# Weight blocks kept as bf16 in DRAM by one group of tiles and read back by the next

## The chip, the cores and the metric

The program runs on all 8 cores of one Trainium2 chip. Every core runs the same instructions on its own data, and no core talks to another. The metric is the time of one execution on the device, in microseconds (us), of the slowest core.

On a core, TensorE (PE in the rows) multiplies matrices, VectorE (DVE), ScalarE (ACT) and GpSimd (POOL) work element by element, and SyncE (SP) issues DMAs. Weights stand in HBM as float32. A DMA that GpSimd issues converts them to bf16 on the way to SBUF.

## The reference

One step of a hybrid decoder layer with D = 2048 for 4 prompts of 2048 rows and 128 samples of 8 rows:

```
h    = rms_norm(x) ; proj = h @ w_in                       # w_in   2048 x 9248
gate = chunk MLP of the first 4096 columns of proj          # u and v, 128-row chunks
ssd  = Mamba-2 scan of the other columns (z, x, B, C, dt)
x    = x + rms_norm(concat(gate, ssd) @ w_out)              # w_out  4096 x 2048
up   = rms_norm(x) @ w_up ; causal conv over rows           # w_up   2048 x 11264
x    = x + rms_norm((gelu(g) * u) @ w_down)                 # w_down 5632 x 2048
```

Outputs are the rows of x and the states of the scan and of the convolutions.

## The kernel before

Each core has 7 row tiles of 128 rows that only bring the scan's state forward ("lite"), 9 prompt tiles and one tile with 16 samples. They are worked off in groups: two lite groups (4 and 3 tiles), then three full groups, here called the first, the second and the last: 4, 4 and 2 tiles. A full group runs through these stages, with a barrier of all engines and all DMAs behind each:

- phase0: norm and transpose of the tiles, no weights
- gate: 8 blocks of w_in (four for v, four for u)
- SSD: 11 blocks of w_in (four for z, six for x, B, C, one small for dt), then the scan tile by tile, in which GpSimd also computes
- wout: 8 blocks of w_out, then a norm
- up: 22 blocks of w_up, each loaded by two DMAs
- down: 16 blocks of w_down, then a norm

All weights are read from HBM once per group. A block is at most 128 x 8192 bf16 (2 MiB in SBUF, 4 MiB of float32 in HBM; a block of w_down has 1.375 MiB). Its source is cut into rows of 512 columns (w_in) or 256 columns (the others), so 2 KiB or 1 KiB at a time.

The class WS streams the blocks. `plan` writes down the whole sequence of blocks ahead of time. Two slots of 128 x 8192 bf16 (`wslot`, channels b0 and b1) stay for the whole program. A stage may add extra slots (`wx`, x0 to x3) where SBUF has room: three in gate, none in SSD, four in wout, four in up, three or four in down. `get` is called where the program needs a block: it first issues loads ahead into every slot whose last block is used up, up to 8 blocks ahead and over the stage's end only into the two lasting slots; then it returns the block. `end_phase` issues what fits for the next stage.

The order of the work is the order of the calls. The class Sched keeps, for each tensor, the regions that were read and written, and makes an instruction wait for every earlier one that overlaps (a reader for the writers, a writer for both). A region is a range of partitions and of bytes in a partition; for a tensor in DRAM the first dimension stands for the partition. Each DMA channel has a semaphore. GpSimd issues every weight load, in program order, and waits in place for what an issue needs. `S.barrier` makes every engine wait for the last instruction of each engine and the last DMA of each channel.

Of the kernel before, what the change touches and what calls it, by code (L numbers as in the profile page):

```python
# [6 lines left out]
BF16 = mybir.dt.bfloat16  # L7
# [8 lines left out]
NMAIN = 9  # L16
NEG = -30000.0
PENG = "pool"


def _esz(dt):
# [303 lines left out]
def build(dbg_stop=10 ** 9):  # L325
    K = KB()
    nc = K.nc
# [32 lines left out]
    o_fconv_s = K.outp("o_fconv_s", [128, 88, 32])  # L360
    o_cv_s = K.outp("o_cv_s", [128, 16, 128])
    xmid = nc.dram_tensor("xmid_scr", [(NMAIN + 1) * 128, D], F32, kind="Internal").ap()

    NSLOT = 2
    import contextlib

    with contextlib.ExitStack() as es:
# [76 lines left out]
        class WS:  # L444
            def __init__(self):
                self.seq = []
                self.seq_phase = []
                self.plan_ph = 0
                self.exec_ph = 0
                self.issued = 0  # L450
                self.pos = 0
                self.slots = [(wslot[i], "b%d" % i) for i in range(NSLOT)]
                self.extras = []
                self.last = {}
                self.assigned = {}

            def plan_phase(self):
                self.plan_ph += 1

            def plan(self, d):  # L460
                self.seq.append(d)
                self.seq_phase.append(self.plan_ph)

            def begin_phase(self, extras=()):
                self.exec_ph += 1
                self.extras = [(t, "x%d" % i) for i, t in enumerate(extras)]
# [10 lines left out]
            def _issue(self, j):  # L477
                d = self.seq[j]
                cands = list(self.slots)
                if self.seq_phase[j] == self.exec_ph:  # L480
                    cands += self.extras
                best = None
                for (t, nm) in cands:
                    lb = self.last.get(nm, -1)
                    if lb < self.pos and (best is None or lb < best[2]):
                        best = (t, nm, lb)
                if best is None:
                    return False
                slot, nm, _ = best
                self.last[nm] = j  # L490
                self.assigned[j] = slot
                off = 0
                for pi, (wd, c0, ncols, nk, r0) in enumerate(d):
                    dst = slot[:, off:off + nk * ncols].rearrange("p (k n) -> p k n", k=nk)
                    src = wd[r0:r0 + nk * 128, c0:c0 + ncols].rearrange("(k p) n -> p k n", p=128)
                    K.dma(dst, src, "w%s_%d" % (nm, pi), eng="pool")
                    off += nk * ncols
                return True

            def get(self, d):  # L500
                i = self.pos
                assert self.seq[i] == d, (i, self.seq[i], d)
                assert self.seq_phase[i] == self.exec_ph, (i, self.seq_phase[i], self.exec_ph)
                while self.issued <= i:
                    ok = self._issue(self.issued)
                    assert ok
                    self.issued += 1
                while self.issued < len(self.seq) and self.issued - i <= 8:
                    if not self._issue(self.issued):
                        break  # L510
                    self.issued += 1
                self.pos += 1
                slot = self.assigned.pop(i)
                views = []
                off = 0
                for (wd, c0, ncols, nk, r0) in d:
                    views.append(slot[:, off:off + nk * ncols].rearrange("p (k n) -> p k n", k=nk))
                    off += nk * ncols
                return views

        ws = WS()
# [5 lines left out]
        def D_in(c0, n):  # L527
            return [(w_in, c0, n, 16, 0)]

        def plan_lite():  # L530
            ws.plan_phase()
            for b in range(5):
                ws.plan(D_in(6144 + 512 * b, 512))
            ws.plan(D_in(9216, 32))

        def plan_full():
            ws.plan_phase()
            for b in range(4):
                ws.plan(D_in(2048 + 512 * b, 512))
            for b in range(4):  # L540
                ws.plan(D_in(512 * b, 512))
            ws.plan_phase()
            for b in range(4):
                ws.plan(D_in(4096 + 512 * b, 512))
            for b in range(6):
                ws.plan(D_in(6144 + 512 * b, 512))
            ws.plan(D_in(9216, 32))
            ws.plan_phase()
            for b in range(8):
                ws.plan([(w_out, 256 * b, 256, 32, 0)])  # L550
            ws.plan_phase()
            for b in range(22):
                ws.plan([(w_up, 256 * b, 256, 16, 0), (w_up, DFF + 256 * b, 256, 16, 0)])
            ws.plan_phase()
            for b in range(8):
                for kh in range(2):
                    ws.plan([(w_down, 256 * b, 256, 22, kh * 22 * 128)])
# [12 lines left out]
        for g in lite_groups:  # L570
            plan_lite()
        for g in full_groups:
            plan_full()
# [140 lines left out]
        def ssd_tile(i, t, full, L, pending=None):  # L714
# [12 lines left out]
            def b3(v):  # L727
                return mk(v, [(1, 32), (0, 64)])

            xdt, xdtd = L["xdt"], L["xdtd"]  # L730
            K.tt(xdt[:, :].rearrange("p (h q) -> p h q", q=64), xs3, b3(dt), ALU.mult, eng=PENG)
            K.tt(xdtd[:, :].rearrange("p (h q) -> p h q", q=64), xdt[:, :].rearrange("p (h q) -> p h q", q=64),
                 b3(dte), ALU.mult, eng=PENG)
            tc0 = i * 128
# [73 lines left out]
            def epilogue():  # L808
                    tmp = L["tmp"]
                    K.tt(tmp[:, :].rearrange("p (h q) -> p h q", q=64), xs3, b3(dsk), ALU.mult, eng=PENG)  # L810
                    K.tt(ysb[:, :], ysb[:, :], tmp[:, :], ALU.add, eng=PENG)
                    K.tt(ysb[:, :], ysb[:, :], L["sz"][:, i, :], ALU.mult, eng=PENG)
                    ssq4 = sm[:, 7, i, 0:4]
# [558 lines left out]
```

How the kernel before makes its waits and increments, by code:

```python
        def run(e, engobj):  # L193
            waited = {}
            for o in self.ops[e]:
                for d in o.deps.values():
                    if d.is_dma:
                        sem = sem_chan[d.chan]
                        val = d.sigval
                        if d.chan == "const":
                            val = 16 * self.chan_count["const"]
                        key = "c" + d.chan
                    else:
                        sem = sem_eng[d.eng]
                        val = d.sigval
                        key = "e" + d.eng
                    if val <= 0:
                        continue
                    if waited.get(key, 0) < val:
                        engobj.wait_ge(sem, val)
                        waited[key] = val
                if o.fn is None:
                    continue
                ins = o.fn(engobj)
                if o.is_dma:
                    ins.then_inc(sem_chan[o.chan], 16)
                elif o.signal:
                    ins.then_inc(sem_eng[e], 1)
```

## Time and profile before

| | us |
|---|---|
| median of 2 runs | 4117.16 (4109.32 to 4125.01) |
| the profiled execution | 4128.32 |
| its span on the slowest core, core 5 | 4126.3 |
| first full group in the trace | 343 to 1634 |
| second full group | 1634 to 2919 |
| last full group (two tiles) | 2919 to 4126 |

Times in the rows count from the start of the span. A stretch is named by the work in it: the second group's gate stage begins at 1664, its SSD projection at 1814, wout at 2186, down at 2698; in the last group gate begins at 2940, SSD at 3081, wout at 3492, up at 3642 and down at 3959.

### The profile page before, as it was taken

What the parts mean: (1) busy time and instruction counts of PE and PEld (TensorE: products, weight loads), DVE (VectorE), ACT (ScalarE), POOL (GpSimd) and SP (SyncE); (2) the same over time, 40 slices, a digit from 0 to 9 for tenths busy, and PEclk for the clock granted to TensorE, in tenths of its full rate; (3) what the DMA queues carried; (4) which work ended last, traced back from release to release, by engine and by line L of the source; (5) the groups of instructions that cost most, each with busy time, mean ns of one, the idle gap of its engine ahead of it and who ended that gap; (6) DMA issues with size and microseconds to landing.
All of it is one profiled execution on the core that took longest, in us unless ns stands there. A gap on an engine that the chain in (4) does not pass through costs nothing.

```text
span 4126.3 us, 48829 instructions; the slowest of 8 cores (4051.3 to 4126.3 us)
## 1 busy us (share of the span) xinstructions
PE 2707.3 (66%) x16714; PEld 1633.6 (40%) x16714; DVE 1738.1 (42%) x3706; ACT 905.6 (22%) x1973; POOL 608.3 (15%) x341
## 2 busy tenths in 40 slices
PE   4564787448499983789437489987366433556655
PEld 2242343137244573334116344467143202444544
DVE  4664227630577402226660267710324754066620
ACT  1223212320222101412331222201231222021100
POOL 0302001440111110000351011110000103011110
PEclk9786998569699996899558799999688656778878
DMA  7584876049799997958109699999879464999999
GB/s 131 69 130 102 115 109 84 0 52 122 148 146 146 139 144 177 152 79 127 21 0 133 133 134 144 148 140 127 204 134 146 100 244 72 152 155 146 152 145 163
DMA packets 666723, 512.29 MB, mean 124 GB/s; under 512 B 17136, under 2 KB 652272, under 8 KB 652656
## 3 DMA queue, kind: packets, MB, share of 16 engines
q0 software_dynamic: 649488, 392.84, 75.8%
q1 hardware_dynamic: 16992, 116.33, 7.9%
q8 instruction: 137, 2.24, 0.2%
q14 instruction: 106, 0.87, 0.1%
HBM read 858.92 MB, written 43.05 MB: 219 GB/s over the span
## 4 chain that ended last, share of the span: by engine, by line
PE 46%; DMA 20%; issue 12%; DVE 11%; ACT 6%; POOL 4%; another core or an unknown queue 1%; DVEq 0%; ACTq 0%; SPq 0%; POOLq 0%
PE psum_f L269 43%; DMA t_wslot<-w_in 5%; DMA t_wx<-w_down 3%; DMA t_wslot<-w_out 2%; DMA t_wslot<-w_up 2%; DMA t_wslot<-w_down 2%; PE psum_b L272 2%; DVE t_St L292 1%; DVE t_rhsU L292 1%; PE psum_b L269 1%; DVE t_acc L307 1%; DMA t_wx<-w_in 1%; POOL t_ysb L292 1%; DMA t_sj<-sstT 1%
## 5 line engine op out<-in xcount | busy, mean ns | idle before, releaser
L269 PE MATMUL psum_f<-t_hT,t_wx 128*128 128x512 bf16 (+2 forms) x3456 | 667.6, 356 | 80.7 <-DMA t_wx<-w_up 40.4
L269 PE MATMUL psum_f<-t_hT,t_wslot 128*128 128x512 bf16 (+2 forms) x3328 | 648.9, 358 | 87.6 <-DMA t_wslot<-w_in 33.4
L269 PEld LDWEIGHTS psum_f<-t_hT,t_wx 128*128 128x128 bf16 x3456 | 347.8, 102 | 388.4 <-issue 95.6
L269 PEld LDWEIGHTS psum_f<-t_hT,t_wslot 128*128 128x128 bf16 x3328 | 335.4, 102 | 380.5 <-issue 105.8
L307 DVE SCALAR_TENSOR_TENSOR t_fa<-t_fr,t_fcw,t_fa 128x512 f32<-128x512 f32 (+1 forms) x528 | 301.0, 611 | 0.0
L269 PE MATMUL psum_f<-t_wslot,t_hT 128*128 128x512 bf16 (+1 forms) x1120 | 229.6, 367 | 68.0 <-DMA t_wslot<-w_in 23.7
L307 DVE SCALAR_TENSOR_TENSOR t_p5y<-t_fo,t_small,t_nfo_sb 128x2048 f32<-128x2048 f32 x10 | 23.5, 2349 | 556.4 <-DMA t_nfo_sb<-nfo 548.9
L269 PE MATMUL psum_f<-t_wx,t_actT 128*128 128x256 bf16 x1672 | 203.2, 287 | 52.7 <-DMA t_wx<-w_down 52.7
L307 DVE SCALAR_TENSOR_TENSOR t_p3m<-t_mo,t_small,t_nmo_sb 128x2048 f32<-128x2048 f32 x10 | 23.5, 2352 | 449.1 <-DMA t_nmo_sb<-nmo 440.6
L269 PEld LDWEIGHTS psum_f<-t_wx,t_actT 128*128 128x128 bf16 x1672 | 171.2, 103 | 83.4 <-issue 56.0
L307 DVE SCALAR_TENSOR_TENSOR t_acc<-t_raw,t_scw,t_acc 128x512 f32<-128x512 f32 (+2 forms) x336 | 195.2, 634 | 0.0
L322 POOL DMA_DIRECT2D t_wslot<-w_in x49 | 56.1, 1145 | 936.4 <-PE psum_f L269 653.7
L322 POOL DMA_DIRECT2D t_wx<-w_up x84 | 95.9, 1149 | 580.6 <-issue 298.1
L272 PE MATMUL psum_b<-t_identb,t_p0xs 128*128 128x128 bf16 x272 | 31.7, 309 | 227.9 <-DVE t_p0xs L300 227.9
L269 PEld LDWEIGHTS psum_f<-t_wslot,t_hT 128*128 128x128 bf16 x1120 | 101.7, 102 | 195.2 <-issue 93.0
L269 PE MATMUL psum_f<-t_wx,t_mixT 128*128 128x256 bf16 x1280 | 151.0, 283 | 38.2 <-DMA t_wx<-w_out 38.2
L269 PE MATMUL psum_f<-t_wslot,t_mixT 128*128 128x256 bf16 x1280 | 149.1, 282 | 40.3 <-DMA t_wslot<-w_out 24.6
L315 ACT COPY t_fr<-psum_f 128x512 f32<-128x512 f32 (+1 forms) x264 | 124.6, 472 | 220.9 <-PE psum_f L269 220.5
L269 PE MATMUL psum_f<-t_rhsU,t_onesb 128*128 128x512 bf16 x160 | 78.2, 589 | 142.2 <-DVE t_rhsU L292 139.5
L269 PE MATMUL psum_f<-t_wslot,t_actT 128*128 128x256 bf16 x1144 | 138.5, 286 | 47.9 <-DMA t_wslot<-w_down 35.7
L289 ACT ACTIVATE t_fgg<-t_fa 128x512 f32<-128x512 f32 (+1 forms) x132 | 73.9, 560 | 426.7 <-DVE t_fa L307 426.6
L269 PEld LDWEIGHTS psum_f<-t_wx,t_mixT 128*128 128x128 bf16 x1280 | 129.5, 102 | 59.4 <-issue 39.9
(179 smaller groups left out, 3601.6 us busy)
## 6 DMA issues: line engine op xcount, KB each, us to landing
t_wslot<-w_in POOLq DMA_DIRECT2D x46, 2048.0 KB, 16.9
t_wx<-w_up POOLq DMA_DIRECT2D x84, 1024.0 KB, 50.2
t_wslot<-w_up POOLq DMA_DIRECT2D x48, 1024.0 KB, 50.2
t_wx<-w_down POOLq DMA_DIRECT2D x28, 1408.0 KB, 37.7
t_wx<-w_in POOLq DMA_DIRECT2D x18, 2048.0 KB, 42.5
t_wslot<-w_down POOLq DMA_DIRECT2D x20, 1408.0 KB, 41.4
t_wslot<-w_out POOLq DMA_DIRECT2D x12, 2048.0 KB, 28.9
t_wx<-w_out POOLq DMA_DIRECT2D x12, 2048.0 KB, 42.3
```

The costliest lines, as they stand in the source:

```text
L269: return self.S.add("pe", lambda e: e.matmul(out, lhsT, rhs, start=start, stop=stop), rd, [out])
L272: return self.S.add("pe", lambda e: e.transpose(out, in_, ident), [in_, ident], [out])
L289: return self.S.add("act", lambda e: e.activation(out, in_, func, **kw), rd, wr)
L292: return self.S.add(eng, lambda e: e.tensor_tensor(out, a, b, op), [a, b], [out])
L307: return self.S.add(eng, lambda e: e.scalar_tensor_tensor(out, a, s, b, op0, op1), rd, [out])
L315: return self.S.add("act", lambda e: e.copy(out, a), [a], [out])
L322: return self.S.add(eng, lambda e: e.dma_start(out=out, in_=in_), [in_], [out], chan=chan)
```

## The change

A scratch tensor `wscr` of 65 blocks is laid out in DRAM as bf16, one block of 128 x 8192 behind the other, so each partition's row of 16 KiB is contiguous. The second full group (number 3, with the lite groups counted) loads its weights as before, and at each `get` outside the up stage it also issues a DMA that writes the block from its slot into `wscr`. The last full group (number 4) loads these blocks from `wscr` by one plain DMA per block, without conversion, in place of the strided float32 load. The up stage (`gph == 3`) and the groups before stay as they are. All of these DMAs are issued by GpSimd.

```diff
+    wscr = nc.dram_tensor("wscr", [65, 128, 8192], BF16, kind="Internal").ap()
...
             def plan(self, d):
                 self.seq.append(d)
                 self.seq_phase.append(self.plan_ph)
+                self.meta.append((self.gid, self.gph, self.gblk))
+                self.gblk += 1
+
+            def scratch_mode(self, j):
+                gid, gph, gblk = self.meta[j]
+                if not USE_WSCR or gph == 3 or gid < 3:
+                    return None, gblk
+                if gid == 3:
+                    return "store", gblk
+                if gid == 4:
+                    return "load", gblk
+                return None, gblk
...
                 slot, nm, _ = best
                 self.last[nm] = j
-                self.assigned[j] = slot
+                self.assigned[j] = (slot, nm)
+                mode, gblk = self.scratch_mode(j)
+                if mode == "load":
+                    used = sum(nk * ncols for (wd, c0, ncols, nk, r0) in d)
+                    K.dma(slot[:, 0:used], wscr[gblk, :, 0:used], "w%s_0" % nm, eng="pool")
+                    return True
...
                     self.issued += 1
                 self.pos += 1
-                slot = self.assigned.pop(i)
+                slot, nm = self.assigned.pop(i)
+                mode, gblk = self.scratch_mode(i)
+                if mode == "store":
+                    used = sum(nk * ncols for (wd, c0, ncols, nk, r0) in d)
+                    K.dma(wscr[gblk, :, 0:used], slot[:, 0:used], "wst_%s" % nm, eng="pool")
```

The order of the instructions on TensorE, VectorE, ScalarE and SyncE stays the same. On GpSimd it changes at the weight DMAs. The rows below are GpSimd's, with what each newly waits for (ch_ is a DMA channel: ch_wb0_0 the load into the first lasting slot, ch_wst_b0 the store out of it; eng_pe is TensorE); a wait that an earlier row already has isn't named again.

The end of the second group's SSD projection, where there are two slots, before:

```order
L322 DMA t1_wslot0<-w_in 128x16x512 [waits ch_wb0_0,eng_pe]
L322 DMA t2_wslot1<-w_in 128x16x512 [waits ch_wb1_0,eng_pe]
L322 DMA t1_wslot0<-w_in 128x16x32 [waits ch_wb0_0,eng_pe]
L322 DMA t2_wslot1<-w_out 128x32x256 [waits ch_wb1_0,eng_pe]
L292 TENSOR_TENSOR t210_xdt<-t189_xs,t208_sm 128x2048 [waits eng_dve]
```

And now:

```order
L323 DMA t1_wslot0<-w_in 128x16x512 [waits ch_wst_b0,eng_pe]
L323 DMA wscr<-t2_wslot1 128x8192 [waits ch_wb1_0]
L323 DMA t2_wslot1<-w_in 128x16x512 [waits ch_wst_b1,eng_pe]
L323 DMA wscr<-t1_wslot0 128x8192 [waits ch_wb0_0]
L323 DMA t1_wslot0<-w_in 128x16x32 [waits ch_wst_b0,eng_pe]
L323 DMA wscr<-t2_wslot1 128x8192 [waits ch_wb1_0]
L323 DMA t2_wslot1<-w_out 128x32x256 [waits ch_wst_b1,eng_pe]
L323 DMA wscr<-t1_wslot0 128x512 [waits ch_wb0_0]
L293 TENSOR_TENSOR t210_xdt<-t189_xs,t208_sm 128x2048 [waits eng_dve]
```

Between two loads stands a store now, and each load waits for the store out of its slot beside TensorE.

The end of the second group's down stage, before (t1_wslot0<-w_in is the last group's first block):

```order
L322 DMA t251_wx2<-w_down 128x22x256 [waits ch_wx2_0,eng_pe]
L322 DMA t249_wx0<-w_down 128x22x256 [waits ch_wx0_0,eng_pe]
L322 DMA t2_wslot1<-w_down 128x22x256 [waits ch_wb1_0,eng_pe]
L322 DMA t1_wslot0<-w_in 128x16x512 [waits ch_wb0_0,eng_pe]
L322 DMA t2_wslot1<-w_in 128x16x512 [waits ch_wb1_0,eng_pe]
```

And now:

```order
L323 DMA t249_wx0<-w_down 128x22x256 [waits ch_wst_x0,eng_pe]
L323 DMA wscr<-t2_wslot1 128x5632 [waits ch_wb1_0]
L323 DMA t2_wslot1<-w_down 128x22x256 [waits ch_wst_b1,eng_pe]
L323 DMA wscr<-t1_wslot0 128x5632 [waits ch_wb0_0]
L323 DMA t1_wslot0<-wscr 128x8192 [waits ch_wst_b0,eng_pe]
L323 DMA wscr<-t250_wx1 128x5632 [waits ch_wx1_0,ch_wb0_0]
L323 DMA wscr<-t251_wx2 128x5632 [waits ch_wx2_0,ch_wst_x1]
L323 DMA wscr<-t249_wx0 128x5632 [waits ch_wx0_0,ch_wst_x2]
L323 DMA wscr<-t2_wslot1 128x5632 [waits ch_wb1_0,ch_wst_x0]
L323 DMA t2_wslot1<-wscr 128x8192 [waits ch_wst_b1,eng_pe]
```

The last group's first two blocks come from `wscr`, with four stores between them, each of which waits for the one before, and the first of them for the reload.

The end of the last group's down stage, before:

```order
L322 DMA t354_wx3<-w_down 128x22x256 [waits ch_wx3_0,eng_pe]
L322 DMA t353_wx2<-w_down 128x22x256 [waits ch_wx2_0,eng_pe]
L322 DMA t2_wslot1<-w_down 128x22x256 [waits ch_wb1_0,eng_pe]
L322 DMA t1_wslot0<-w_down 128x22x256 [waits ch_wb0_0,eng_pe]
L322 DMA t351_wx0<-w_down 128x22x256 [waits ch_wx0_0,eng_pe]
```

And now:

```order
L323 DMA t354_wx3<-wscr 128x5632 [waits ch_wx3_0,eng_pe]
L323 DMA t353_wx2<-wscr 128x5632 [waits ch_wx2_0,eng_pe]
L323 DMA t2_wslot1<-wscr 128x5632 [waits ch_wb1_0,eng_pe]
L323 DMA t1_wslot0<-wscr 128x5632 [waits ch_wb0_0,eng_pe]
L323 DMA t351_wx0<-wscr 128x5632 [waits ch_wx0_0,eng_pe]
```

Order and waits are the same; the source is another, and a row of a partition is one run.

## Rows read from the trace of the kernel before

**Rows 1.** The page: the span, and the DMA queues (packets, MB, share of 16 engines).

```profile
span 4126.3 us, 48829 instructions; the slowest of 8 cores (4051.3 to 4126.3 us)
...
q0 software_dynamic: 649488, 392.84, 75.8%
q1 hardware_dynamic: 16992, 116.33, 7.9%
```

**Rows 2.** Stretches (length, busy us per engine, granted clock, DMA share, GB/s).

```profile
1664.00:1814.00 150.00, 123.46 (x593) 56.07 (x594) 36.76 (x91) 45.98 (x95) 9.14 (x8) 0.93 0.80 127
1814.00:1969.00 155.00, 146.46 (x729) 67.26 (x728) 68.76 (x154) 36.34 (x63) 10.76 (x10) 0.99 0.74 110
2186.00:2324.00 138.00, 115.91 (x1024) 101.70 (x1022) 0.00 (x0) 12.33 (x33) 14.63 (x10) 0.92 1.03 123
2698.00:2885.00 187.00, 159.20 (x1408) 139.75 (x1408) 0.00 (x0) 11.92 (x32) 21.08 (x16) 0.93 1.07 131
...
3642.00:3943.00 301.00, 196.72 (x1408) 153.76 (x1408) 201.86 (x895) 57.41 (x215) 48.38 (x42) 0.82 1.26 151
```

**Rows 3.** Chain of waits, second group: start, us, what (a DMA: issue to landing).

```profile
1829.90 16.17 DMA t_wslot<-w_in
...
1953.47 6.91 PE psum_f L269 x32
...
2257.75 4.92 another core or an unknown queue
...
2307.99 15.52 DMA t_wslot<-w_up
...
2868.38 16.37 DMA t_wslot<-w_in
```

**Rows 4.** Chain of waits, last group.

```profile
3062.33 17.74 DMA t_wslot<-w_in
...
3470.81 20.71 DMA t_wslot<-w_out
...
3962.97 37.14 DMA t_wx<-w_down
...
4062.05 39.25 DMA t_wx<-w_down
```

**Rows 5.** DMA issues: what, queue, count, KB each, median us to landing.

```profile
t_sj<-sstT SPq DMA_DIRECT2D x16, 1024.0 KB, 5.4
o_sst_s<-t_sj SPq DMA_DIRECT2D x16, 1024.0 KB, 3.9
xmid_scr<-t_p3m SPq DMA_DIRECT2D x10, 1024.0 KB, 4.4
```

**Rows 6.** TensorE by shape, last group's SSD, wout, down: busy, mean ns | idle before.

```profile
L269 PE MATMUL psum_f<-t_wslot,t_hT 128*128 128x512 bf16 x128 | 32.4, 418 | 23.2 <-DMA t_wslot<-w_in 16.6 <-DVE t_raw L316 6.6
L269 PE MATMUL psum_f<-t_hT,t_wslot 128*128 128x256 bf16 x44 | 6.6, 326 | 3.9 <-DMA t_wslot<-w_in 3.9
...
L269 PE MATMUL psum_f<-t_wx,t_mixT 128*128 128x256 bf16 x256 | 34.0, 302 | 26.4 <-DMA t_wx<-w_out 26.4
L269 PE MATMUL psum_f<-t_wslot,t_mixT 128*128 128x256 bf16 x256 | 33.1, 298 | 19.2 <-issue 15.2 <-DMA t_wslot<-w_out 3.5 <-ACT t_mo L315 0.6
...
L269 PE MATMUL psum_f<-t_wx,t_actT 128*128 128x256 bf16 x440 | 63.5, 317 | 38.5 <-DMA t_wx<-w_down 38.5
L269 PE MATMUL psum_f<-t_wslot,t_actT 128*128 128x256 bf16 x264 | 34.6, 299 | 28.5 <-DMA t_wslot<-w_down 28.5
```

**Rows 7.** TensorE in order of time, last group: start, us, what [idle before].

```profile
2967.74 8.53 PE L269 MATMUL psum_f<-t_wx,t_hT 128*128 128x512 bf16 x32 [12.06 <-DMA t_wx<-w_in]
2981.66 8.40 PE L269 MATMUL psum_f<-t_wx,t_hT 128*128 128x512 bf16 x32 [5.39 <-DMA t_wx<-w_in]
...
3541.75 7.15 PE L269 MATMUL psum_f<-t_wx,t_mixT 128*128 128x256 bf16 x64 [2.09 <-DMA t_wx<-w_out]
...
4080.02 4.96 PE L269 MATMUL psum_f<-t_wslot,t_actT 128*128 128x256 bf16 x44 [1.02 <-DMA t_wslot<-w_down]
```

More of the change, by code:

```diff
@@ L18 @@
 PENG = "pool"
+USE_WSCR = True
 def _esz(dt):
@@ L455, in __init__, with plan_group @@
                 self.assigned = {}
+                self.meta = []
+                self.gid = -1
+                self.gblk = 0
+                self.gph = 0
+            def plan_group(self):
+                self.gid += 1
+                self.gblk = 0
+                self.gph = -1
             def plan_phase(self):
                 self.plan_ph += 1
+                self.gph += 1
             def plan(self, d):
@@ L530, in plan_lite @@
         def plan_lite():
+            ws.plan_group()
             ws.plan_phase()
@@ L536, in plan_full @@
         def plan_full():
+            ws.plan_group()
             ws.plan_phase()
```

## The prediction

> **What bounds the kernel now.** Read first the page: the span is 4126.3 us, and the GpSimd queue (q0), which carries only the weights, occupies the 16 DMA engines for 75.8% of it [rows 1]. That share says that the weight stream may be the limit, not where. So read next the table of stretches [rows 2]: in the second group (four row tiles) TensorE is busy 123 of 150 us in the gate stage, 146 of 155 in the projection of the SSD stage, 116 of 138 in wout and 159 of 187 in down. Its weights come just in time. The last group has two tiles, so half the matmul work for the same weights: there TensorE waits for DMA in nearly every block [rows 6, 7]. Its up stage is the extreme, 301 us with TensorE busy 197 [rows 2], and the change leaves it alone. Then the chain of waits [rows 3, 4], which gives the durations of single transfers.
>
> **Prices.** A 2 MiB block of w_in (4 MiB of float32 read): back to back 13.9 us, the distance between two TensorE starts that both waited for such a load (2967.74 and 2981.66) [rows 7]; alone 16.2 us [rows 3]. So a load issued only after the one before has landed pays 2.3 us of hand-over. w_down: 11 landings from 4000.11 to 4101.30, 9.2 us each [rows 4]. w_out: four loads from 2186 to 2262.7, 19.2 us each [rows 3]; I take 16, between this and w_in's 13.9 for the same bytes.
>
> No row has a store of a bf16 block or its reload. The nearest are float32 transfers of 1 MiB in long rows on the other queue: a store lands in 3.9 us, a load in 5.4 [rows 5], and that queue moved 116.33 MB in 7.9% of 4126.3 us, 2.94 us per MiB [rows 1]. I take 2.94: a 2 MiB store moves in 5.9 us and lands in 6.9 when nothing is ahead of it; a down block (1.375 MiB) moves in 4.0 and lands in 5.0; a 2 MiB reload moves in 5.9, alone 8.3. Bounds for the 2 MiB store: 3.2 us (2.3 of the 3.9 is hand-over) and 8.8 us (4.4 us [rows 5] for each MiB, all of it moving). For the reload: 5.9 and 10.8 (5.4 for each MiB).
>
> The Trainium skill (DMA: Bandwidth & Descriptors, "Anatomy of one DMA") gives a DMA about 2.0 us plus bytes over 436 GB/s, and says that most of the fixed part is waiting until the last byte is confirmed, longest in HBM; this speaks against a chain of stores. For a 1 MiB store it gives 4.4 us, where the row has 3.9 [rows 5]. With its 4.8 us of moving for 2 MiB the sum below would be an estimated 4111 us.
>
> **What the change adds, in the second group.** 43 stores are put into POOL's queue, each behind the loads issued at that point. A store waits until its block has landed and, since the scheduler takes all blocks of wscr for one region, until the store before has landed. Nothing computes with a store, but behind it on POOL stand the next loads, and a load into a slot now waits for the store out of that slot. All weight DMAs share one queue and land in order of issue. So the stream becomes rounds: load, store behind it, hand-over. What hid the loads, several of them in flight, is gone; what is late next is the weight for TensorE, or the barrier, which waits for every DMA.
>
> - Gate. The three extra loads land 51 us after the start (1.2 issue, 2.3, 3 x 13.9, and 5.9 for the stage's own two 1 MiB tables). Store 0: 57. Three rounds of 16.2 + 5.9 = 22.1: 123. Two stores alone, 6.9 each: 137. Two rounds with the prefetch of the next stage: 181. The stage now takes 150 [rows 2]: **+31**.
> - SSD projection, two slots only. The first load is issued after 15.9 us (1829.90) [rows 3]; the eighth lands after seven rounds more and 16.2, at 186.8, and its block takes TensorE 15.5 (from 1953.47 to the end of the stretch) [rows 3]: 202 instead of 155 [rows 2]: **+47**. In the scan behind it no weights are needed.
> - wout. The fourth extra load lands 77 us after the start [rows 3]; store 83; two rounds of 16 + 2.3 + 5.9: 131; four stores alone: 159; then w_up's first two loads 15.5 [rows 3], a store 5.9 and two more loads 15.5: 196, where the barrier now passes at 138 [rows 2, 3]: **+58**.
> - down. The third extra load lands 40 us after the start (as in the last group, 4000.11 [rows 4]); store 44; 11 rounds of 9.2 + 2.3 + 4.0: 214.5; a reload for the last group 8.3, four stores 20, a reload 8.3: 251 instead of 187 (2868.38 + 16.37) [rows 3]: **+64**.
>
> Together +200 us. The stores on this path add up to 34 times 2 MiB (8, 7, 8, and 16 of 0.69).
>
> **What it removes, in the last group.** Each of 43 loads reads half the bytes, in long rows.
> - Gate: the two waits of TensorE for t_wx, 12.06 and 5.39 [rows 7]: -17.4. The SSD stage starts 6.6 us late now because its prefetch lands 17.74 us after issue [rows 4, 6]; at 8.3 it lands before TensorE is done: -6.6.
> - SSD: 16.6 + 3.9 us of waits for w_in [rows 6], of which 2 stay since a reload (8.3) is a little longer than a block's matmuls: -18.5. Behind this VectorE sets the pace: nothing.
> - wout: its first load takes 20.71 us with everybody waiting [rows 4], then 8.3: -12.4. The other idle time, 26.4 + 3.5 + 0.6 [rows 6], goes, since 5.9 is under TensorE's 7.15 per block [rows 7]: -30. TensorE is busy 67.1 us [rows 6], 8.4 a block, where one behind a short pause takes 7.15; eight at 7.15, plus 3 for a slow first one, are 60: -7.
> - up: nothing; its loads stay.
> - down: 67.0 us idle [rows 6], of which 6 stay (the first reloads queue behind w_up's last loads): -61. Busy 98.1 [rows 6] for 16 blocks, then 16 x 4.96 [rows 7] plus 3: -16.
>
> Together -169 us. Sum: 200 - 169 = +31. Made against the profiled execution, 4128.3 us, this is 4159; that execution is 11 us over the median of 4117.16, so the forecast is **4148 us**: no change that counts. What a measurement can tell here is 2%, 82 us.
>
> **Rivals.**
> *The stores decide it* (slower). Every core stores while the core beside it loads and stores; if a 2 MiB store takes over 7.4 us of moving in the rounds (31 + 34 x 1.5 = 82), the second group loses more than the last can give back. For it: the same 1 MiB load takes 5.4 us in one row, and weight loads of the same bytes 13.9 or 19.2 depending on stage. Against: 3.9 for most stores [rows 5]. At 8.8 the loss is 299, the net +130: 4247 us. A reload at 10.8 has the same sign: wout and down would be DMA-bound again (86 and 119 us where 60 and 82 are reckoned), +63: 4211.
> *The stores hide* (faster). They move the other way than the loads, from SBUF to HBM. If each engine writes the store while it reads the next load, only the waits stay: at 2.6 us per 2 MiB or less the net is -82. For it: nothing in the trace has a store behind a load on q0. Against: a round makes the next load wait for the store, so there is little to overlap with but the load ahead. At 1.5 us the loss is 50, the net -119: 3998 us. The Trainium skill (DMA: Bandwidth & Descriptors, "Two DMAs through the same engine are not ordered") says that an engine's read and write sides are separate queues, which would make this overlap possible.
> *The reload is no faster* (the change doesn't do what it says). If HBM and not the conversion and the 1 or 2 KiB rows limits the loads, a reload of half the bytes still halves; only if the queue itself moved no more bytes per us than now would it cost 13.9: gain 0, net +200: 4317 us. Against: the other queue moves 2.94 us per MiB, q0 392.84 MB in 75.8% of the span, 8.3 per MiB written [rows 1].
>
> **How the numbers follow.** Within 2% (4035 to 4199): 0.65, the likeliest, 4148. Stores decide it or the reload is slow: 0.20, and no faster reload 0.03: slower 0.23. Stores hide: faster 0.12. With the bounds of the store alone the time runs from 4056 (3.2 us) to 4247 (8.8 us); I take 4055 to 4245, which leaves out the far rivals at both ends.
>
> **What will show it.** In the second group of the changed profile: wscr stores landing about 7 us after issue when alone and one load, one store in turn in POOL's queue; the four stages longer by about 31, 47, 58 and 64 us; barriers of wout and down ended by wscr or by loads behind it. In the last group: reloads alone about 8 us, TensorE without DMA waits in wout and down (about 60 and 82 us), up still about 300. HBM read falls and written rises by about 78 MB each. I am wrong if stores overlap the loads ahead (rounds of 16 to 18 us instead of 22), if a store or a reload takes 1.5 times its price, or if TensorE in the last group is slowed by something else than weights.

## The result, and the profile after

The changed kernel takes 1.0186 times the time of the kernel before, 95% interval 1.0125 to 1.0247: on the median of 4117.16 us that is 4194 us, 77 us slower. What counts here as a change is 2%, 82 us; the interval reaches past it, so whether this counts is not settled. Forecast were 4148 us, range 4055 to 4245, "within 2%" at 0.65. Seven of the twelve executions of the changed kernel had one die at a lower clock; ratio and profile leave these out.

From the page of the changed kernel, the span and the queues (packets, MB, share of 16 engines), against [rows 1]:

```profile
span 4182.0 us, 48838 instructions; the slowest of 8 cores (4153.0 to 4182.0 us)
...
q0 software_dynamic: 544256, 470.57, 69.8%
q1 hardware_dynamic: 16992, 116.33, 7.5%
...
HBM read 781.19 MB, written 120.78 MB: 216 GB/s over the span
```

GpSimd's queue now moves 470.57 MB instead of 392.84: 77.7 MB of stores came in, and as much was taken off HBM reads. Its share of the engines fell from 75.8% to 69.8%. So the change did what it says, the queue got less busy, and the kernel got slower.

Where the time went stands in the next table. A stage runs from its first TensorE instruction to the first of the next one (down: to the first VectorE instruction of the norm behind it); the figures are means over the eight cores of each profiled execution (mean span 4100.4 us before, 4167.4 after), so they differ by some us from the slowest core's stretches [rows 2]. All stages ahead of the second group are within 4 us of before.

| stage | before | after | difference | forecast |
|---|---|---|---|---|
| second group: gate | 148.3 | 180.5 | +32.2 | +31 |
| SSD projection | 168.5 | 222.0 | +53.5 | +47 |
| wout | 148.1 | 204.3 | +56.2 | +58 |
| down | 188.5 | 283.1 | **+94.6** | **+64** |
| last group: gate, to the first block of SSD | 138.8 | 115.7 | -23.1 | -24.0 |
| SSD projection | 156.0 | 135.2 | -20.9 | -18.5 |
| scan and wout's first load | 253.9 | 244.3 | -9.6 | -12.4 |
| wout | 131.2 | 91.2 | -39.9 | -37 |
| up | 315.1 | 311.0 | -4.1 | 0 |
| down | 155.3 | 85.1 | -70.1 | -77 |

With the small stages the second group is 235.9 us longer (forecast 200) and the last 165.6 shorter (169).

The stretches of the changed kernel that answer to [rows 2] (us, busy time of PE, PEld, DVE, ACT, POOL, granted clock, DMA share, GB/s): gate, SSD projection, wout and down of the second group, then up and down of the last:

```profile
1656.00:1838.00 182.00, 120.11 (x580) 55.38 (x590) 36.13 (x90) 45.95 (x95) 13.58 (x16) 0.87 0.90 197
1838.00:2046.00 208.00, 158.74 (x702) 70.39 (x717) 66.94 (x152) 35.27 (x59) 15.83 (x19) 0.87 0.81 179
2264.00:2454.00 190.00, 118.31 (x1024) 102.75 (x1024) 0.00 (x0) 11.91 (x32) 19.09 (x18) 0.81 0.94 177
2828.00:3110.00 282.00, 180.30 (x1408) 148.96 (x1408) 0.08 (x1) 12.08 (x33) 28.75 (x32) 0.80 0.83 169
3770.00:4074.00 304.00, 196.80 (x1408) 154.86 (x1408) 204.35 (x909) 58.02 (x219) 46.90 (x42) 0.83 1.22 153
4081.00:4161.00 80.00, 78.95 (x703) 69.57 (x701) 0.00 (x0) 6.12 (x17) 7.28 (x14) 0.97 0.69 254
```

The second group's down takes 282 us with TensorE busy for 180 and the DMA engines at 0.83: neither is full, which is the mark of a chain of waits. The last group's down is TensorE and nothing else, 78.95 of 80 us.

The chain of waits shows the rounds (start, us, what; a DMA from issue to landing): three rounds of the SSD projection, two stores of wout with no load ahead, two rounds of down and the two reloads behind them, then the last group's first reload of w_out, its wout and its down:

```profile
1878.21 20.73 DMA wscr<-t_wslot
1900.97 20.17 DMA wscr<-t_wslot
...
1992.95 20.72 DMA wscr<-t_wslot
...
2392.70 6.53 DMA wscr<-t_wx
2399.76 7.93 DMA wscr<-t_wx
...
2887.90 15.82 DMA wscr<-t_wx
...
3048.75 15.65 DMA wscr<-t_wslot
3065.02 9.14 DMA t_wslot<-wscr
...
3099.52 9.78 DMA t_wslot<-wscr
...
3649.76 9.91 DMA t_wslot<-wscr
3660.76 58.46 PE psum_f L270 x512
...
4080.51 79.45 PE psum_f L270 x704
```

Nothing computes with a store, yet the long links of the second group's chain are stores: each lands behind the load issued ahead of it, and the next pair is issued only then. In SSD five rounds lie between 1878.21 and 1992.95, 22.95 us each; in down nine between 2887.90 and 3048.75, 17.87 us each. Within such a round of down (GpSimd's DMAs issued between 2886 and 3048: count, KB each, median us from issue to landing), the load lands first and the store, issued 1.3 us behind it, 3.7 us later; 0.7 us after that the next load is issued:

```profile
wscr<-t_wx POOLq DMA_DIRECT2D x6, 1408.0 KB, 15.6
t_wx<-w_down POOLq DMA_DIRECT2D x6, 1408.0 KB, 13.2
t_wslot<-w_down POOLq DMA_DIRECT2D x4, 1408.0 KB, 13.4
```

GpSimd's waits between 2860 and 3065, within down (in all, times, longest):

```profile
POOL t_wslot L323 <- DMA wscr<-t_wslot: 98.9, 5, 32.1
POOL t_wx L323 <- DMA wscr<-t_wx: 95.5, 6, 17.0
```

In the last group nothing interrupts TensorE from the first matmul of a stage to the last: 512 matmuls in 58.46 us, 704 in 79.45.

### The profile page after: what moved, and what is told of

It is laid out like the page before. It is cut to its first block, busy times and chain, and to the rows that moved or that the text cites. A ratio compares the mean times of both kernels' runs of the same rounds, so it can differ in the third digit from the quotient of the medians.

```text
span 4182.0 us, 48838 instructions; the slowest of 8 cores (4153.0 to 4182.0 us)
## 1 busy us (share of the span) xinstructions
PE 2692.4 (64%) x16565; PEld 1634.8 (39%) x16714; DVE 1738.4 (42%) x3706; ACT 905.4 (22%) x1973; POOL 599.0 (14%) x384
## 3 DMA queue, kind: packets, MB, share of 16 engines
q0 software_dynamic: 544256, 470.57, 69.8%
## 4 chain that ended last, share of the span: by engine, by line
PE 41%; DMA 26%; DVE 11%; issue 8%; ACT 7%; POOL 4%; another core or an unknown queue 1%; DVEq 0%; ACTq 0%; SPq 0%; POOLq 0%
PE psum_f L270 39%; DMA wscr<-t_wslot 9%; DMA wscr<-t_wx 5%; DMA t_wslot<-w_in 2%; DMA t_wx<-w_down 2%; PE psum_b L273 2%; DVE t_St L293 1%; DVE t_rhsU L293 1%; DMA t_wslot<-w_up 1%; DVE t_acc L308 1%; DMA t_wslot<-wscr 1%; DMA t_wx<-w_up 1%; POOL t_ysb L293 1%; DMA t_sj<-sstT 1%
## 5 line engine op out<-in xcount | busy, mean ns | idle before, releaser
L270 PE MATMUL psum_f<-t_hT,t_wslot 128*128 128x512 bf16 (+2 forms) x3279 | 658.4, 362 | 118.2 <-DMA t_wslot<-w_in 59.6
L273 PE MATMUL psum_b<-t_identb,t_p0xs 128*128 128x128 bf16 x272 | 31.7, 309 | 243.6 <-DVE t_p0xs L301 243.6
L316 ACT COPY t_fr<-psum_f 128x512 f32<-128x512 f32 (+1 forms) x264 | 124.4, 471 | 218.7 <-PE psum_f L270 218.7
L273 PE MATMUL psum_b<-t_identb,t_p3xs 128*128 128x128 bf16 x160 | 18.7, 310 | 224.1 <-DVE t_p3xs L301 224.1
L270 PEld LDWEIGHTS psum_f<-t_wslot,t_mixT 128*128 128x128 bf16 x1280 | 129.9, 102 | 57.6 <-issue 37.6
L270 PEld LDWEIGHTS psum_f<-t_wslot,t_actT 128*128 128x128 bf16 x1144 | 117.7, 104 | 83.1 <-issue 63.1
```

Of the source, the lines that this page charges most:

```text
L270: return self.S.add("pe", lambda e: e.matmul(out, lhsT, rhs, start=start, stop=stop), rd, [out])
L273: return self.S.add("pe", lambda e: e.transpose(out, in_, ident), [in_, ident], [out])
L316: return self.S.add("act", lambda e: e.copy(out, a), [a], [out])
```

## The experiments

The verdicts, with the change of the three full groups against the profile of before (means over the cores; the two lite groups moved only where it is said). A single time without a ratio is that of the profiled execution; the kernel before, timed beside these kernels, took 4120 to 4138 us at its fastest. A full group that a kernel leaves alone differs from before by -4.5 to +13.5 us in these profiles, so a difference of that size in one group is not read as an effect. No interval lies wholly beyond 2%.

| kernel | ratio or time | first | second | last group |
|---|---|---|---|---|
| the change | 1.0186 [1.0125, 1.0247] | -1.7 | +235.9 | -165.6 |
| stores only | 4384.8 us | -1.2 | +252.1 | +13.5 |
| small stores only | 4180.6 us | -4.5 | +52.7 | +11.2 |
| small stores, own tensors | 4190.5 us | +10.4 | +42.8 | +9.9 |
| own tensors | 1.0126 [1.0045, 1.0207] | -3.0 | +216.0 | -163.8 |
| own tensors, stores by SyncE | 1.0019 [0.9990, 1.0048] | +2.7 | +162.8 | -163.8 |
| down stage alone | 4168.8 us | +2.9 | +105.7 | -75.1 |
| stored in the first group | 0.9928 [0.9894, 0.9962] | +178.4 | -30.2 | -159.7 |
| converted in the scans, all at once | 1.0043 [1.0007, 1.0079] | +53.7 | +76.8 | -103.3 |
| w_down, three a tile | 0.9920 [0.9887, 0.9952] | +49.6 | -8.2 | -74.7 |
| the same and w_out, w_up | 0.9974 [0.9925, 1.0022] | +43.8 | +55.2 | -124.4 |
| **w_down, two a tile** | **0.9794 [0.9776, 0.9812]** | +4.2 | -10.3 | -70.1 |
| conversions in all gaps | 0.9883 [0.9855, 0.9911] | +20.0 | +31.7 | -99.6 |

### Stores without reloads

```diff
-                if gid == 4:
-                    return "load", gblk
```

> The second group's stores stay, the last group loads the float32 weights as the kernel before does. Theory (two separate parts, the cost in the second group and the gain in the last): the second group keeps its loss by stage (gate +32, SSD +53, wout +56, down +94, together about +235 us against the kernel before) and the last group is that of the kernel before, so the time is about 4120 + 240 = 4360 us. Rival (the loss in down comes partly from the reloads and from the store that waits for a reload): down's loss falls to the +64 of the prediction, and the time is about 4325.

4384.8 us. The second group loses 252 us and the last is as before within the spread named above. The change is in the main the sum of two separate parts, a loss of some 240 us and a gain of some 165. They touch in the tail of down, where the last group's first two blocks are loaded: 15.5 and 15.3 us from issue to landing as float32 here, 9.1 and 9.8 as reloads in the change. So down loses about 107 us here, more than the 95 in the change, and the rival falls.

### Small stores: the waits without the bytes

Nothing is reloaded, and of each block only 64 columns are stored, so what lies in the scratch is incomplete.

```diff
-    K.dma(wscr[gblk, :, 0:used], slot[:, 0:used], "wst_%s" % nm, eng="pool")
+    K.dma(wscr[gblk, :, 0:64], slot[:, 0:64], "wst_%s" % nm, eng="pool")
```

> As the run with stores alone, but each store writes 64 columns of the block (128 bytes of a partition) and not all of it, so what is stored is incomplete; nothing reads it. All waits stay, the bytes are gone. Theory (a round costs the load, the hand-over and the store's bytes, each once): rounds of SSD fall from 22.4 to about 17.5 us and those of down from 17.8 to about 14.3 us, with the load in a round of down still at 13.4; loss gate 0 to 5, SSD 18, wout 15, down 42, time about 4195 us. Rival (the loads in down's rounds are slow because they share HBM with stores): the load in a round of down falls to 11.5 us, its loss to about 20, time about 4165.

4180.6 us, between the two. Without bytes the second group still loses 52.7 us: nothing in gate (+0.3), 4.2 in SSD, 7.8 in wout, but 39.4 in down. So of the 252 us that the stores cost without reloads about 200 hang on the bytes, and the pure waits sit almost all in the stage that the forecast missed. Three rounds of its chain of waits in down, and a store with no load ahead:

```profile
2750.72 11.12 DMA wscr<-t_wx
2763.90 11.29 DMA wscr<-t_wx
...
2843.24 11.16 DMA wscr<-t_wx
...
2901.72 1.71 DMA wscr<-t_wx
```

Such a store lands in 1.7 us, but a round from 2750.72 to 2843.24 takes 13.22 us (seven rounds). This is one load after another, each alone. From issue to landing the load takes a median of 12.4 us here:

```profile
t_wx<-w_down POOLq DMA_DIRECT2D x6, 1408.0 KB, 12.4
```

The prediction reckoned 9.2 + 2.3 = 11.5 for it. The theory had it stay at 13.4 and the rival fall to 11.5; it lies between, so a load that shares its stream with whole stores takes about 0.9 us longer. Why is not shown.

### Small stores into own tensors: which wait?

```diff
-    wscr = nc.dram_tensor("wscr", [65, 128, 8192], BF16, kind="Internal").ap()
+    wscr = [nc.dram_tensor("wscr%d" % i, [128, 8192], BF16, kind="Internal").ap() for i in range(65)]
```

(and the 64 columns and no reloads, as above)

> Stores of 64 columns only (the blocks in the scratch are not complete, nothing is read back), each into its own scratch tensor, so no store waits for the store before it. In the same kernel with one scratch tensor the second group lost 52 us to waits alone, 39 of them in down, where one load at a time was in flight. Theory A (the store's wait for the store before it, which stands behind a load in the ring, makes the rounds serial): own tensors bring the loads back to back, down +5 or less, second group +10 or less, about 4125 us. Theory B (the store's wait for its own block's load, in GpSimd's program order ahead of the next load, makes them serial): no change, down +39, second group about +50, about 4170 us.

4190.5 us; down +32.8, the second group +42.8. Theory B holds: the rounds stay at 13.3 us (seven, between the stores issued at 2781.44 and 2874.49). A store's wait for the store before it is worth little: in the tail of down, from the issue of the first prefetched load to that of the second, 18.0 us instead of 23.1. What makes the rounds serial is the store's wait for its own block, which stands on GpSimd ahead of the next load.

### Own tensors with whole stores, and stores by SyncE

The first takes the region of wscr apart as above, with stores and reloads whole; the second also moves the stores out of GpSimd's queue:

```diff
-    K.dma(wscr[gblk][:, 0:used], slot[:, 0:used], "wst_%s" % nm, eng="pool")
+    K.dma(wscr[gblk][:, 0:used], slot[:, 0:used], "wst_%s" % nm, eng="sp")
```

> The changed kernel with 65 scratch tensors in place of one, so that no store waits for the store before it and no reload is a reason for a store to wait; the wait of a load for the store out of its slot stays. Theory (the rounds come from the load's wait and the shared queue): only the stores that went out alone gain, about 10 of them from 7.2 to 5.2 us, down's tail a little more: gate -4, wout -10, down -15, time about 30 us below the changed kernel, 4165 us. Rival (the chain of stores makes the rounds): rounds of SSD fall from 22.4 to 16 us, the second group's loss to about a third, time about 4040.

Ratio 1.0126: the second group +216 instead of +236, 20 us less where the theory had 30.

> 65 scratch tensors, and the stores are issued by SyncE on its own queue, so that they don't stand behind the loads on GpSimd's queue. Theory (queueing behind the loads and the wait for it are the cost, not the bytes): the rounds vanish, a store lands within about 8 us of its issue and before its slot is wanted; what stays is the share of the DMA engines where they are full, wout about +45 and down about +60, gate and SSD under +10 each; the last group keeps its -165; time about 4120 - 45 = 4075 us. Rival (the bytes are the cost, whoever issues them): the second group keeps 34 times 5.2 us, about +180, time about 4135; and if the two queues slow each other on the engines, more.

Ratio 1.0019, 4136.0 us: the rival's figure. With no store in front of a load on GpSimd, gate still loses 18 us, SSD 44, wout 41 and down 56. What a store beside a load does is in the DMA issues of this kernel's SSD stretch (queue, count, KB each, median us to landing), and below them the same loads in the kernel before:

```profile
wscr<-t_wslot SPq DMA_DIRECT2D x7, 2048.0 KB, 12.9
t_wslot<-w_in POOLq DMA_DIRECT2D x6, 2048.0 KB, 24.8
```

```profile
t_wslot<-w_in POOLq DMA_DIRECT2D x8, 2048.0 KB, 15.3
```

From issue to landing the load is stretched from 15.3 to 24.8 us, of which up to 8.4 pass behind the load ahead, and the store from the 6.5 to 8.5 it takes alone to 12.9. From landing to landing a block now takes 21.8 us (five, from 1892.09 to 2001.06) where it took 15.5 before: 6.3 us more, about what a store of it costs by itself. The Trainium skill (DMA: Bandwidth & Descriptors, "Queues, rings and completion order") says that each DMA engine takes turns between the queues that it has work for; these rows agree: load and store both grow, and the engines are busy for 0.93 of the stretch from 1837 to 2040. So a store on the other queue is still paid for by the load. Whether it is the engines alone or also the memory behind them that the two share, no run here separates.

Against the stores on GpSimd's queue with own tensors (+216) the second group saves 53 us here. The waits without the bytes cost 42.8 us (small stores, own tensors), so most of what is saved are the waits. That leaves, as an estimate from these runs, about 173 us for the bytes on the one queue and at most 163 on the other.

### The down stage alone

```diff
-                if not USE_WSCR or gph == 3 or gid < 3:
+                if not USE_WSCR or gph != 4 or gid < 3:
```

> The change as it is (GpSimd stores, one scratch tensor), but only for the 16 blocks of the down stage; gate, SSD and wout load as before in both groups. Theory (each stage's cost and gain is its own): second down +95, last down -70, all other stages within 3 us of before: about 4117 + 25 = 4142 us. Rival (the down stage's excess over the forecast is carried in from the earlier stages, by the queue or the clock): second down about +64 as forecast, sum -6, about 4111 us.

4168.8 us: down of the second group +108.0, of the last -70.0, the other stages within a few us but for an up stage 10 us shorter. Down's excess is its own and is not carried in (it is 13 us above the change's, since the last group's first two blocks come as float32, as with stores alone). Even alone this stage does not pay for its reload.

### Stored once, reloaded twice

Own tensors and SyncE's stores, with the roles of the groups moved:

```diff
-                if gid == 3:
+                if gid == 2:
                     return "store", gblk
-                if gid == 4:
-                    return "load", gblk
-                return None, gblk
+                return "load", gblk
```

> Own scratch tensor for each block and stores by SyncE's queue as in the run before it, but the blocks are stored in the FIRST full group and read back in the second and in the last, so each store pays for two reloads. Theory (stage effects add; a store costs the stage in which it moves, a reload saves what the stage waited for its loads): first group +160 (gate +18, SSD +44, wout +41, down +57, as the second group had in e4), last group -166, second group about -80 (wout 148 to about 120, down 188 to about 160 by TensorE's own time, gate and SSD about -12 each): sum -86, about 4031 us, 0.979 of before. Rival (with four tiles the second group is bound by TensorE and VectorE, so reloads give it no more than about -20): sum about -25, 4092 us, 0.994.

0.9928: the rival's figure. The first group pays 178 us, and the second gets back only 30 from its reloads. The stretch of the second group's down stage (columns as above) says why:

```profile
2881.00:3051.00 170.00, 155.24 (x1407) 138.18 (x1405) 0.00 (x0) 16.28 (x38) 8.44 (x16) 0.96 0.42 152
```

With four tiles TensorE is busy 155 of 170 us, where it was busy 159 of 187 with float32 loads [rows 2]; the reloads leave the DMA engines at 0.42 and have nothing more to give.

### Converted where the DMA engines are idle

A stage of loads has no room for stores, so the next kernels make the scratch from the float32 weights themselves, DRAM to DRAM, in the scans; the later loads of such a block read the scratch and wait for the conversions, while the barriers do not:

```diff
+        def convert(d, gblk, chan):
+            off = 0
+            for (wd, c0, ncols, nk, r0) in d:
+                dst = wscr[gblk][:, off:off + nk * ncols].rearrange("p (k n) -> p k n", k=nk)
+                src = wd[r0:r0 + nk * 128, c0:c0 + ncols].rearrange("(k p) n -> p k n", p=128)
+                K.dma(dst, src, chan, eng="pool")
+                off += nk * ncols
...
+                    if k in CVK.get(cvgid[0], ()):
+                        cv_pop()
```

> No store beside a load: blocks are converted from the f32 weights straight into the scratch (DRAM to DRAM) during the scans of the first and second full groups, where the kernel before moves next to nothing by DMA (scan 205 us and 203 us long). In the first scan all 16 blocks of w_down, four to a tile, read back in all three down stages; in the second scan 11 of the 22 blocks of w_up, every other one, read back in the last up stage. Theory (what a copy costs is set by the stage in which its bytes move; in an idle stage it is free): 16 x 9.2 to 13.2 us = 147 to 211 us and 11 x 15.5 to 20.7 us = 171 to 228 us of conversion about fill the two scans. Down goes to its TensorE time, 2 x 79.45 = 159 us in the first two groups (-28 each) and -70 in the last; the last up is no longer held by a load of 14.1 us for each block but by VectorE (202 us of 315), about -100. Sum -226: about 3890 us, 0.945 of before. Rival (a conversion holds GpSimd and delays the scan, or doubles in price because it reads and writes DRAM): the scans grow by 20 to 30 us each and the first w_out load is late behind the queue, sum about -160 to -180: 3940 to 3960 us, 0.96. Rival 2 (the reload brings nothing where TensorE is near its limit): first and second down unchanged, about 3945.

1.0043. The gains came (the three down stages -14, -10 and -70, the last up -34 of an expected 100; why no more was not followed up), but the scans grew by 61 and 85 us. The row of GpSimd's conversions in the first scan (busy, mean ns, idle before):

```profile
L323 POOL DMA_DIRECT2D wscr<-w_down x16 | 21.6, 1357 | 89.8 <-issue 89.8
```

GpSimd stood idle for 89.8 us ahead of issuing them, and the scan's products on GpSimd stood behind.

### Fewer conversions to a tile

```diff
+            cv_tile(cvgid[0], i)
             tc0 = i * 128
```

with three w_down blocks a tile in the first scan and one in the second; the second kernel has w_out (in the short scans of the lite groups) and w_up too.

> Conversion from the f32 weights straight into the scratch in the scans, w_down only, and paced: three of its 16 blocks after each tile's products on GpSimd in the first scan, the last four, one a tile, in the second scan; read back in the down stages (12 blocks in the first group, all 16 in the second and the last). In the run before it, with four to a tile and then w_up, the scans grew by 61 and 85 us. Theory (GpSimd, which issues the transfers, stood waiting for room in its ring and so delayed the scan's own products; the transfers themselves disturb nothing): three blocks of about 14.5 us fit into a tile's 51 us, so the ring never fills, scans within 5 us of before, first down about -10, second -10, last -70: about -90 to -95, 0.978 of before. Rival (the transfers slow the scan themselves, 61 us for 16 blocks): the first scan grows by about 45 and the second by about 15, sum about -30, 0.993.

0.9920; the first scan +54 (12 blocks), the second +4.4 (four). In order of time on GpSimd, first scan (start, us, what, idle before):

```profile
700.58 4.04 POOL L322 DMA_DIRECT2D wscr<-w_down  x3
...
738.23 2.71 POOL L322 DMA_DIRECT2D wscr<-w_down  x2
776.25 1.33 POOL L322 DMA_DIRECT2D wscr<-w_down  x1 [35.30 <-issue]
777.59 3.63 POOL L292 TENSOR_TENSOR t_tmp<-t_xs,t_h 128x2048 bf16<-128x2048 bf16 x1
```

GpSimd runs ahead of the scan, so the second tile's three come 38 us after the first's. The sixth waits 35.30 us, and with it the product t_tmp; the only other such wait in this scan is 14.04 us. In both cases the issue went 0.3 to 0.4 us after the last transfer under way had landed (775.9 and 889.7). The two waits make 49 of the 54 us. What room the issue waits for is not shown: in the second case a single transfer was under way.

> The same pacing with more in it: five of the eight w_out blocks in the two short scans ahead of the first full group (three and two, one a tile), 12 w_down blocks in the first scan, four w_down and five w_up blocks in the second. Theory (idle transfer time is free as long as the ring does not fill): as the run with w_down alone, and the last wout -20 to -25, the last up -15 (11 blocks gave -34), the scans within 5 us: about -130, 0.968. Rival (a tile of a short scan lasts 13 us and a w_out block takes about 18, so GpSimd waits there, and the second scan overfills): short scans +15 to +25, second scan +15, sum about -85, 0.979.

0.9974. The last wout gained 31.5 us and the last up 26, but the second scan, with three to four transfers a tile, grew by 68.5, and the lite groups by 22.7 in all: there GpSimd waited for nothing, but the chain of waits has a 1 MiB load of the next x at 17.27 us beside the conversions, where it took 7.01 before.

### Two a tile, and all gaps

```diff
+                    if k == 6:
+                        cv_tile(cvgid[0] + 10, i)
```

> Conversion of w_down into the scratch in the scans again, but two blocks to a tile, one after the tile's products on GpSimd and one behind the epilogue of the tile before it: eight blocks in the first scan, eight in the second. With three a tile in one place the first scan grew by 54 us for 12 blocks and the fourth to sixth were issued only as the ones ahead landed; with one a tile the second scan grew by 4 us for four. Theory (GpSimd's wait for room in the ring is the cost, and two blocks of about 14 us in a tile of 50 us never fill it): scans +5 to +10 each, first down about -7, second -10, last -70: about -70 to -77, 0.982 of before. Rival (each transfer slows the scan by 4.5 us): +36 each, sum about -15, 0.996.

**0.9794 [0.9776, 0.9812]**, below both kernels, though the interval does not lie wholly beyond 2%. The profiled execution, 4085.4 us, was the longest of five (the others 4045 to 4050), so its stages are, if anything, too long. The scans are +1.2 and +4.8 us, the down stages -12.9, -11.1 and -62.9. GpSimd in the first scan:

```profile
778.32 1.38 POOL L322 DMA_DIRECT2D wscr<-w_down  x1
779.71 3.63 POOL L292 TENSOR_TENSOR t_tmp<-t_xs,t_h 128x2048 bf16<-128x2048 bf16 x1
...
793.28 1.38 POOL L322 DMA_DIRECT2D wscr<-w_down  x1
```

Sixteen transfers in the two scans, and no idle time ahead of any. The rival, that the transfers themselves slow the scan (+36 us each), falls.

> Conversions spread over the gaps of the transfers: w_down eight blocks in the first scan (two a tile), two behind wout of the first group, three behind its down stage, three in the second scan; w_up four blocks in the second scan, two behind wout and two behind down of the second group, read back in the last up. Theory: the scans +5 to +15 each; the stages of norm and residual, in which only 1 MiB loads and stores move, +0 to +5 each; first down about -9, second -10, last -70, last up -15 to -25: sum about -80 to -100, 0.978 of before. Rival (the residual stages wait for their own 1 MiB transfers beside the conversions, and the next stage's first load stands behind them): +10 to +15 at each of four places, sum about -45, 0.989.

0.9883. The scans stay clean (+1.3 and +4.9), and the last up gains 35; but the stages behind down, in which the chain runs through 1 MiB transfers on SyncE's queue, grow by 26.3 and 17.7. Their chain of waits in the first group, beside three conversions:

```profile
1595.29 14.84 DMA t_p5m<-xmid_scr
...
1612.59 16.42 DMA ymain<-t_p5y
```

The four stores of this stage have a median of 13.7 us and the four loads of 16.4; in the kernel before it is 4.8 and 9.0. A stage in which the weight queue rests is not idle if the chain runs through the other queue. The second up is also 10 us longer in this run; that was not followed up.

## Why the prediction was right or wrong

The time, 4194 us, lies in the range, and "within 2%" holds for the ratio itself but not for all of its interval. The net was forecast at +31; the profiled span grew by 55.7, and the mean span by 67.

**The chain of rounds: right.** Stores alone land in 6.5 to 8.5 us (6.9 forecast), and a load and its store take turns. The gate's +32.2 and wout's +56.2 are the forecast's 31 and 58. SSD's round is 22.95 us for 22.1; over its seven rounds that is 6 of the 6.5 us by which it was missed.

**The term that failed is down's: 11 rounds of 9.2 + 2.3 + 4.0 = 15.5 us.** The trace has 17.87, and 11 times the difference is 26 of the missing 31 us. The store was priced well: it lands 3.7 us behind its load, where 4.0 were reckoned. The load was not: issued alone it lands after 13.2 to 13.4 us, not 11.5, and 0.7 us more pass from the store's landing to the next issue. With next to no bytes in the stores the load still takes 12.4 us and the round 13.22. The 2.3 us had been taken from a w_in block, 13.9 back to back against 16.2 alone [rows 3, 7], and carried to w_down, whose back-to-back price was a mean of 11 landings [rows 4] that lie 7.0 to 15.4 us apart in the trace. None of the rows has a w_down load issued alone, but the trace of before has one issued when nothing else was under way, at 2699.11, with two more issued right behind it; its price would have shown that 11.5 us is short:

```profile
t_wx<-w_down POOLq DMA_DIRECT2D x1, 1408.0 KB, 15.3
```

The other steps of down fit only together, which is luck: on the slowest core the first store landed about 7 us earlier than forecast, and the tail of two reloads and four stores took 44 us where 36.6 were reckoned. A reload alone takes 9.1 to 9.9 us, there and ahead of wout, not 8.3.

**The gains: right, 165.6 of 169.** Wout and its first load gave 49.5 of 49.4, down 70.1 of 77. The forecast for down counted from up's last matmul, 165 us [rows 6]; by that count the mean over the cores went from 164.8 to 89.6, 75 us. In the table the idle time ahead of down's first matmul stands under up. TensorE's own time in down was sized right: 79.45 us without a break, from the 4.96 us of one block [rows 7], at a granted clock of 0.97.

**The rivals.** *The stores decide it* came closest: the second group lost 236, not 200. But the excess is mostly the lone loads of down, and not the store's bytes, which cost about what was forecast. *The stores hide* fell twice. Behind a load on the same queue they land 3.7 us (1.375 MiB) and 5.1 to 6.9 us (2 MiB) after it; on a queue of their own they put the loads' landings 6.3 us further apart. The Trainium skill's separate read and write sides (DMA: Bandwidth & Descriptors, "Two DMAs through the same engine are not ordered") were to make an overlap possible; the runs here show none that takes off more than the waits. *The reload is no faster* fell: 512 matmuls of wout ran without one wait, and the first reload took 9.91 us where the load took 20.71 [rows 4].

**What was not weighed.** The forecast put the whole question on the price of a store, and not on where the store stands. The same 16 blocks cost 56 to 108 us when written in a down stage, and 6 us when written in two scans.

## What to carry to other kernels

A copy made for later reuse is paid for in the stage in which its bytes move: put it where the chain runs through no DMA at all, and few enough at a time that the issuing engine, which has work of its own in that stage, never waits to issue. A wait put on an engine that also issues loads costs the depth of the prefetch behind it, so price the loads that follow as issued one by one, from a row of that very load, and not from its back-to-back rate. Before staging, look at which consumer really waited for loads: here the two-tile group gave back 165 us and the four-tile group 30 for the same reloads.

## What the runs showed of the hardware that was not expected

- An issue on GpSimd's queue that has to wait did so until everything under way had landed: in the two cases of one scan it went 0.3 to 0.4 us after the last landing, after 35.30 and 14.04 us. Up to five w_down conversions had gone out ahead without a wait, and in the second case only one transfer was still under way.
- A conversion from DRAM to DRAM, which writes what the store would have written, takes little longer than the load of the same block: two a tile, they landed in 13.3 to 15.7 us when nothing was ahead of them, where a load alone took 12.4 to 13.4.
- A 1 MiB transfer on SyncE's queue takes two to three times as long beside conversions on GpSimd's: behind down in the first group, medians of four, 13.7 us for a store and 16.4 for a load, for 4.8 and 9.0 in the same stage of the kernel before.
